# Stick-breaking attention ahead of delta state and local attention for the sample rows of layer 1

## What was changed

The stage list of the layer-1 sample rows takes the order that layer 0 has already: stick-breaking, then delta state, then local attention, in place of delta state, local attention, stick-breaking. The stages themselves, their lengths and the expert steps stay as they are.

```diff
-return [paced(heads(u, m), 14)] + ([cached, delta, windows] if u.l == 0 else [delta, windows, cached]) + [
+return [paced(heads(u, m), 14)] + [cached, delta, windows] + [
         paced(gated_norm(u, e, first_w_out), 6), paced(out_projection(u, e), 30), paced(again, 8),
         paced(queries_sample(u, e), 35), paced(choose_tile(u, e), 20)]
```

## What the kernel has to compute

```python
qa, ka, va, qb, kb, vb, zb, bb, ab, qc, kc, vc = split_cols(h @ w_in, IN_SPLITS)
o_a = merge_by_denominator(branches).reshape(B, T, A_W)            # local attention
o_b, new_delta = gated_delta_chunked(qd, kd, vd, g, beta, delta_prev)
o_c = stick_break_attend(qc, k_all_c, v_all_c, pos, ...)           # over the paged cache
mixed = jnp.concatenate([o_a, o_b, o_c], axis=-1) @ w_out
x = x + gt1 * mixed
x = x + gt2 * peer_ffn(h2, peer_wq, peer_keys, peer_u, peer_v)

def expert_block(args):                # PEER: 128 experts for each token
    xk, ik, gk = args
    act = jax.nn.gelu(jnp.einsum('nd,ned->ne', xk, u_tab[ik]))
    return jnp.einsum('ne,ned->nd', gk * act, v_tab[ik])
```

## The kernel as it stood

| | us |
|---|---|
| time, median of 3 runs | 4137.72 (4126.3 to 4140.68) |
| the profiled execution, its own time | 4137.48 |
| its span in the profile | 4135.6 |
| VectorE busy | 2508.2 (61%) |
| GpSimd busy | 2286.7 (55%) |
| TensorE busy | 2376.9 (57%) |

### One profiled run, no edit

How to read it: one execution, slowest core, us unless ns; L and a number is a source line. 1 busy time by engine, 2 the same in 40 slices (tenths; PEclk the granted TensorE clock), 3 DMA queues, 4 the chain that set the end, 5 groups by cost and what they waited for, 6 DMA issues and landing times. The chain is left out here.

```text
span 4135.6 us, 41962 instructions
## 1 busy us (share of the span) xinstructions
PE 2376.9 (57%) x12302; PEld 1332.1 (32%) x12302; DVE 2508.2 (61%) x5506; ACT 659.6 (16%) x1773; POOL 2286.7 (55%) x2244
## 2 busy tenths in 40 slices
PE   5836778384676474657765539585565134432364
PEld 2523636062335231543443127243331111100120
DVE  1383544677748967693496767717938784457612
ACT  1114111111330111013111011241120100000100
POOL 0174000367676567466765764766557655655575
PEclk7967887586687787777877769797876556665675
DMA  6654145899999999999999999999999989999998
GB/s 255 210 182 137 49 166 191 272 342 325 342 374 358 401 382 404 378 361 382 404 378 400 405 354 392 375 364 370 369 344 387 351 323 337 397 369 406 397 387 254
DMA packets 503181, 1372.43 MB, mean 332 GB/s; under 512 B 67530, under 2 KB 210291, under 8 KB 495612
## 3 DMA queue, kind: packets, MB, share of 16 engines
q0 software_dynamic: 306176, 1107.44, 70.0%
q1 hardware_dynamic: 178348, 245.52, 16.9%
q10 hardware_dynamic: 18432, 16.79, 1.2%
HBM read 1357.79 MB, written 11.95 MB: 331 GB/s over the span
## 5 line engine op out<-in xcount | busy, mean ns | idle before, releaser
L2605 POOL DMA_INDIRECT arena<-in_peer_u_dram,arena x1056 | 1086.6, 1029 | 1032.3 <-DVE arena L2661 438.4
L2605 POOL DMA_INDIRECT arena<-in_peer_v_dram,arena x1056 | 1053.1, 997 | 542.3 <-issue 273.9
L2661 DVE CUSTOM_DVE_ANT_0 arena<-arena,banks 128x1024 f32<-128x1024 f32 x809 | 946.7, 1216 | 66.4 <-DMA arena<-in_peer_u_dram,arena 59.2
L2771 PE MATMUL banks<-arena 128*32 128x512 f32 x4096 | 672.6, 788 | 436.0 <-DMA arena<-in_peer_v_dram,arena 380.2
L2771 PEld LDWEIGHTS banks<-arena 128*32 128x32 f32 x4096 | 144.7, 129 | 866.5 <-issue 862.3
L2661 DVE CUSTOM_DVE_ANT_0 arena<-arena 128x1024 f32<-128x1024 f32 (+1 forms) x247 | 293.1, 1222 | 185.8 <-DMA arena<-in_peer_u_dram,arena 180.1
L842 PE MATMUL banks<-arena 128*128 128x256 f32 (+1 forms) x1024 | 248.5, 405 | 17.3 <-PEq L832 17.3
L842 PEld LDWEIGHTS banks<-arena 128*128 128x128 f32 x1024 | 206.0, 204 | 62.3 <-issue 30.3
L2256 POOL DMA_INDIRECT arena<-in_cache_sb_k_dram,arena x64 | 84.0, 1312 | 211.4 <-POOLq L2249 179.8
L836 PE MATMUL banks<-arena 128*128 128x264 f32 (+1 forms) x768 | 184.4, 402 | 24.6 <-PEq L832 24.6
L836 PEld LDWEIGHTS banks<-arena 128*128 128x128 f32 x768 | 152.1, 200 | 60.9 <-issue 36.2
(11 more groups left out here) (368 smaller groups left out, 3756.0 us busy)
## 6 DMA issues: line engine op xcount, KB each, us to landing
arena<-in_w_in_dram SPq DMA_DIRECT2D x52, 1024.0 KB, 16.6
arena<-in_w_ada_dram SPq DMA_DIRECT2D x48, 1024.0 KB, 7.8
arena<-in_w_out_dram SPq DMA_DIRECT2D x24, 1024.0 KB, 11.8
arena<-in_peer_wq_dram SPq DMA_DIRECT2D x24, 1024.0 KB, 16.5
arena<-in_peer_u_dram,arena POOLq DMA_INDIRECT x1056, 7.9
arena<-in_peer_v_dram,arena POOLq DMA_INDIRECT x1056, 7.0
arena<-in_cache_sb_k_dram SPq DMA_DIRECT2D x128, 128.0 KB
arena<-in_cache_sb_v_dram SPq DMA_DIRECT2D x128, 128.0 KB
```

The source lines that it names most:

```text
L2605: pool_.indirect_dma_start(G_[g % GR][0:b.parts, :], None, tables[0 if which == "u" else 1], bass.IndirectOffsetOnAxis(ap=rows_of, axis=0) ...
L2661: vec.tensor_tensor_reduce(row, row, h, 1.0, 0.0, ALU.mult, ALU.add, b.AV[0:b.parts, n:n + 1]).then_inc(freed_by_dve, 1)
L2771: last = pe_.matmul(ps[6 + i][j * QUAD:(j + 1) * QUAD, :], DR[:, r % NDR, j, :], G_[b.of_row[4 * r + j] % GR][:, i * GBLK:(i + 1) * GBLK], ...
```

## A guess before measuring

The last window was taken as bounded by the gathers' bytes where DMA engines are full, and by VectorE where it holds the ring of gathered rows. Terms of 28 more, 22 less and 20 less gave 14 less: 4,124 us, range 4,092 to 4,160.

## Measured

Run time stayed within half a per cent, up by 0.33%.

| | before | after |
|---|---|---|
| median of 20 runs each, us | 4133.96 | 4148.49 |
| lowest to highest, us | 4123.47 to 4150.18 | 4136.36 to 4166.51 |
| ratio, with its 95% interval | | 1.0033 (1.0021 to 1.0046) |
| the profiled execution, its own time, us | 4137.48 | 4143.33 |
| its span, us | 4135.6 | 4141.5 |

The kernel became slower by 14.5 us, 0.3%, and the interval of the ratio lies above 1. The same instructions run and the same 1372.43 MB move; only when they do so differs.

The account below looks back on a forecast made before the run.

Parts of the forecast that it names:

- VectorE would be the limit of the u phase: Tile a's u rows: VectorE needs about 265 us, the phase about 278 with waits, from some 250: 28 us more.
- The 265: VectorE's work in tile a's u phase, in us: 136 dots at about 1.3 each, the keys' 73 and small operations.
- The work that leaves in exchange: Tile a's u phase: the two stages moving out take away some 55 us of VectorE work, an estimate.
- tile a's v phase would give back 22 us: Loses 16.8 MB of keys, gets some 9 MB values and 2 MB states; about 230 to 208 us at 400 GB/s.
- tile b's u phase would give back 20 us: Loses 16.8 MB of values, gets 8 MB and some 35 us of VectorE work: about 215 to 195 us.
- The sum: Over the three phases of the last window: 28 us more, 22 less and 20 less make 14 us less.
- The path named as the strongest to a slower kernel: Beside u rows, half of VectorE's 72 us of waits for keys would stop dots: about 4,160 us; slower had chance 0.25.

Follow-up runs that it names:

- the three stages later and shorter: The changed kernel with an empty layer-1 stage of length 115 ahead of stick-breaking and the three stages shortened to 105, 55 and 55; 4179.29 us, ratio 1.01.

## Looking back

### Why the prediction was wrong

**The main cause.** Stick-breaking moved to the front, and with it 73 us of VectorE's multiplications and sums over cached keys went from a stretch where VectorE was mostly idle (tile a's v rows, which TensorE adds up: the v phase, 83.5 us busy of 231.6) into the stretch where VectorE sets the pace (tile a's u rows, which VectorE multiplies: the u phase). The u phase grew from 246.0 to 282.6 us. Three more kernels show that this is the cause. With that work cut out, the changed kernel's u phase fell to 253.4 us and its time from 1.0033 to 0.9954 of the time before, 33 us; the kernel before, with the same cut, only to 0.9991, 4 us, which is within its uncertainty (0.9968 to 1.0014). With the sum over the keys doubled in the changed kernel, 36.4 us more of VectorE's work, the u phase grew by 38.3 us and the median by 37. The two cut kernels also give the other side: without the keys' work the new order is better than the old by 0.9991 - 0.9954 = 0.0037, some 15 us. That is what the rest of the move brings. So the 14 us that were measured divide into a cost of 33 - 4 = 29 and a gain of 15; the division follows from the same ratios and is no second proof of their size. With the half widths of the intervals added in squares, the 33 are uncertain by some 8 us, the 29 by some 12 and the 15 by some 11.

The prediction was 4,124 us, 14 less than the time before that it started from, with a range of 4,092 to 4,160. The range held 4,148 us; the direction was wrong. That the range held is in part luck: its upper end was the time of a path, VectorE waiting for halves of keys, that is not the one the slowdown took. Step by step:

- **That VectorE would be the limit of the u phase: right, and its term too small.** The prediction put the phase 28 us longer, from 250 to 278; it grew by 36.6, from 246.0 to 282.6. That its end came out so near is luck, as its two parts missed in opposite directions: VectorE was to need 265 us and was busy for 239.8, and it was to wait for 13 us and was not busy for 42.8. The 265 counted about 1.3 us for each dot; in the kernel after, dots in a row start every 1.14 us (3,249.95 and 3,251.09 us). The work that leaves in exchange, delta state and local attention, was put at 55 us; its instructions add up to 47, and 6 us of stick-breaking's other work come beside the 73 of the keys. VectorE's busy time rose by 33.6 us (206.15 to 239.79).
- **That tile a's v phase would give back 22 us: 16.7 came back.** It was to fall to 208 us and took 214.9: its bytes were priced at 400 GB/s, and it ran at 376. The trace shows one stop in it that the forecast had left out, a burst of 64 TensorE products of delta state. With delta state and local attention exchanged, so that the burst falls into tile b's u phase, the v phase took 206.3 us at 403 GB/s, one execution against one.
- **That tile b's u phase would give back 20 us: 12.8 came back.** Its end was right (195 forecast, 193.6 measured); its length before, read as 215, was 206.4.
- **The sum.** Forecast: 28 - 22 - 20 = -14. Measured in the profiles: 36.6 - 16.7 - 12.8 = +7, in medians +14.5. The three terms had the right signs and were off by 9, 5 and 7 us, all in favour of the change. The step that failed is the size of these terms, the growth of the u phase first (28 forecast, 36.6 measured). That miss alone would have left a gain of 5 us; it took all three to turn a small difference of estimates round. The other 7 of the 14.5 us lie outside the three phases, in the start and the tail, and their cause is open.
- **The path named as the strongest to a slower kernel occurred once, and small.** It was that VectorE would wait in order for halves of keys, for about 36 us, and so stop the dots. The 71.9 us of such waits before became 14.7, in one wait at the start. The waits had been beside v rows, with DMA full; beside u rows VectorE's own work gave the halves time to land: with that work cut out of the changed kernel, they are 49.6 us again. And the one wait took the place of another: before, VectorE stood 15.77 us in the same phase for that burst of delta state, which has moved out. VectorE's time not busy in the u phase hardly changed, 39.9 us before and 42.8 after.

The one wait that was left, in the kernel after (start us, us, engine, line, operation, then the idle time before it and its releaser):

```profile
3255.45 13.08 SPq L2223 DMA_DIRECT2D arena<-in_cache_sb_k_dram  x16
...
3267.04 2.29 DVE L2372 TENSOR_TENSOR arena<-arena 128x2048 f32<-128x2048 f32 x1 [14.73 <-DVEq L2229]
...
3273.55 0.94 POOL L2605 DMA_INDIRECT arena<-in_peer_u_dram,arena  x1 [19.27 <-DVE arena L2661]
```

While VectorE stands 14.73 us before the first half of the keys, no dot frees a ring buffer, and GpSimd starts no gather for 19.27 us. The wait of delta state that it replaced, in the kernel before:

```profile
3318.39 0.19 DVE L2026 TENSOR_TENSOR arena<-banks,arena 128x32 f32<-128x32 f32 x1 [15.77 <-DVEq L2024]
...
3321.44 0.94 POOL L2605 DMA_INDIRECT arena<-in_peer_u_dram,arena  x1 [17.61 <-DVE arena L2661]
```

The stop in the v phase, in the kernel after:

```profile
3622.11 11.29 PE L1975 MATMUL banks<-arena 128*128 128x2 f32 x64
...
3637.22 0.94 POOL L2605 DMA_INDIRECT arena<-in_peer_v_dram,arena  x1 [10.38 <-PE banks L2771]
```

TensorE runs delta state's 64 products for 11.29 us ahead of the v rows in its list; the ring stays full and GpSimd waits 10.38 us. The stretch around it shows it in the DMA share (the column before GB/s):

```profile
3600.00:3625.00 25.00, 16.42 (x102) 6.09 (x94) 1.90 (x10) 6.11 (x18) 17.20 (x19) 0.70 1.04 411
3625.00:3650.00 25.00, 18.07 (x94) 10.49 (x93) 9.56 (x22) 0.88 (x6) 12.54 (x8) 0.64 0.52 186
```

On the price of the keys: the Trainium skill, page "VectorE: DVE Perf Modes", section "The TRN2 errata — SBUF-src ops pay a fixed extra latency per instruction", gives (N + 151) / 0.96 ns for an fp32 `tensor_tensor` add over N elements, 2,291 ns for 2,048. This trace agrees, for a multiplication: 2,288 ns after and 2,292 before.

### What to carry to other kernels

Ask for each engine's work of a stage which engine holds the ring beside it: work added on the engine that frees the gathers' buffers was paid in full here (38.3 us for 36.4), and the same kind of work beside rows that another engine consumes cost nothing that could be measured. Taking work away gives back less where another limit is near: 67 us less of it shortened the u phase by 29, as DMA was then full and VectorE waited longer for the keys. When a reorder lengthens one phase and shortens others, the forecast is a small difference of large terms; size what leaves each phase from that phase's own busy time, as a window over the phase's own bounds shows it, and don't claim a direction that the terms' errors can turn. Squeezing stages into fewer steps to move them elsewhere can make new in-order waits: the kernel that did so had 56.9 us of waits for cached values on TensorE beside v rows and ended at 4,179 us, 43 above the kernel before in the same runs.

### What the runs showed of the hardware

With expert rows of 4 KB alone in flight, a stretch of 25 us moved 419 GB/s (kernel after, 3,975 to 4,000 us, DMA share 1.03), and with halves of the cache beside them 400 to 403 (kernel before, 3,525 to 3,675 us). The Trainium skill, page "HBM Reference", section "Specifications (TRN2)", says that a core streaming alone reaches some 425 GB/s, bounded by its 16 DMA engines; this trace comes within 2% of it.

TensorE's granted clock stood at 0.50, its lower level of 1.2 GHz, in the kernel after from 3,275 to 3,425 us, where TensorE had no matmul at all. In the tail it differed between executions with the same stages: from 3,925 to 3,950 us it was 0.86 in the profile of the kernel before and 0.57 in that of the kernel after, with TensorE busy for 23.98 and 25.00 of 25 us. That may be why tails differ by some 10 us; it was not tested, and the clock alone does not order them: a tail with a mean clock of 0.69 took 238.3 us (kernel before) and one of the same stages with 0.68 took 249.8 (the three stages later and shorter).
